# Differential attention with the values as stationary operand, a feature-major head norm, and the output projection inside the attention loop

## The diff under test

The exponentials become the moving operand of the value products and V the stationary one: two matmuls of 512 columns (both maps, 256 queries) per step, accumulated in one PSUM bank with features on partitions. The denominators come from matmuls with 32 columns of ones, on four column tiles of 64 queries each. The ratio -lambda z1/z2 is spread over the partitions by two matmuls and multiplied into the second map; since the head norm removes a common factor, the first map is not divided, and z1 enters with epsilon in the mean square, which is a matmul too. The norm's factor is made on ScalarE by Ln and Exp. The gate projection yields features on partitions, so no transposes are left. The blocks run head by head within a query range, and 28 of the 32 halves (128 rows x 512 columns) of the output projection are done inside the loop, one per 8 steps. The row factor of the final norm moves to GpSimd. The diff, cut; removed lines stand mostly in the functions above.

```diff
 LN_EPS = 1e-5
 LAM_INIT = 0.2
-VW = 130
-NP = NT // 2
-NG_ITERS = 32 * NP
+QB = 256
+NGRP = 32
+NSTEP = 256
+RING = 8
+NIT = 272
...
-    Eb, _ = sb("Eb", [128, 3, 2, 512], BF16, at=Z_at + 16384)
+    Eb, _ = sb("Eb", [128, RING, 2, 512], BF16, at=Z_at)
+    ob, _ = sb("ob", [128, 2, 2, QB], F32, at=Z_at + 16384)
...
+    OB, ZB, CM, OP = PB[:, 0, :], PB[:, 1, 0:128], PB[:, 2, 0:QB], PB[:, 3, :]
+    OUT_MM = [1, 1, 1, 1, 2, 2]
+
+    def out_start(k):
+        return 32 * (k // 4) + 48 + 8 * (k % 4)
+
+    OUT_AT = {out_start(k): k for k in range(28)}
...
         for tt in range(NT):
-            tm_group(96 + tt, 0, tt)
+            fm_group(96 + tt, 0, tt % 4, tt // 4)
...
         def scores(g):
...
+            r, p = g // 8, g % 8
+            h, qb = r % 4, r // 4
             for kp in range(2):
                 kt = 2 * p + kp
                 for j in range(2):
                     ins = pe.matmul(PA[:, 2 * (g % 2) + j, kp * 256:(kp + 1) * 256],
                                     lhsT=KT[64 * j:64 * j + 64, h, kt * 128:(kt + 1) * 128],
...
+                                    rhs=QT[64 * j:64 * j + 64, h, qb * QB:(qb + 1) * QB], start=True, stop=True,
                                     skip_group_check=True)
             ins.then_inc(s_sc, 1)
 
+        def zsum(g):
+            r, p = g // 8, g % 8
+            if p == 0 and r >= 1:
+                pe.wait_ge(s_zo, 5 * (r - 1) + 3)
+            for kp in range(2):
+                for c in range(4):
+                    ins = pe.matmul(ZB[32 * c:32 * c + 32, :], lhsT=onesz[:],
+                                    rhs=Eb[:, g % RING, :, kp * 256 + 64 * c:kp * 256 + 64 * c + 64],
+                                    start=(p == 0 and kp == 0), stop=(p == 7 and kp == 1), tile_position=(0, 32 * c),
+                                    skip_group_check=True)
+            if p == 7:
+                ins.then_inc(s_z, 1)
+
+        def ratio_rows(r):
+            pe.wait_ge(s_zo, 5 * r + 5)
+            if r >= 1:
+                pe.wait_ge(s_rst, 2 * (r - 1) + 1)
+            pe.matmul(CM, lhsT=ones32[:], rhs=cm[:, r % 2, 0, :, :], start=True, stop=False)
+            pe.matmul(CM, lhsT=ones32[:], rhs=cm[:, r % 2, 1, :, :], start=False, stop=True).then_inc(s_c, 1)
+
+        def mean_square(r):
+            pe.wait_ge(s_om, 2 * r + 1)
+            pe.wait_ge(s_sq, r + 1)
+            pe.wait_ge(s_zm, 2 * r + 2)
+            pe.matmul(CM, lhsT=onesm[:], rhs=sq[:, r % 2, :], start=True, stop=False)
+            pe.matmul(CM, lhsT=ones32[:], rhs=z1m[:, r % 2, :, :], start=False, stop=True).then_inc(s_ms, 1)
+
         def pv(g):
...
+            r, p = g // 8, g % 8
+            h = r % 4
+            if p == 0 and r >= 1:
+                pe.wait_ge(s_od, r)
             for kp in range(2):
...
+                ins = pe.matmul(OB.rearrange("p (j q) -> p j q", j=2), lhsT=Vg[:, 2 * p + kp, h, :],
+                                rhs=Eb[:, g % RING, :, kp * 256:(kp + 1) * 256],
+                                start=(p == 0 and kp == 0), stop=(p == 7 and kp == 1))
             ins.then_inc(s_pv, 1)
+
+        def out_mm(k, ft, acc):
+            t, hf = k // 2, k % 2
+            ins = pe.matmul(acc, lhsT=yT[:, ft, t * 128:(t + 1) * 128], rhs=wout[:, ft, hf * 512:(hf + 1) * 512],
+                            start=(ft == 0), stop=(ft == 7))
+            if ft == 7:
+                ins.then_inc(s_po, 1)
 
         pe.wait_ge(s_add, 32)
         pe.wait_ge(s_ya, 12)
         scores(0)
         scores(1)
         pe.wait_ge(s_ya, 16)
...
+        pe.wait_ge(s_mem, 6)
+        for i in range(NIT):
+            b, ph = i // 8, i % 8
+            if i < NSTEP:
+                pe.wait_ge(s_e, i + 1)
+            if i + 2 < NSTEP:
+                scores(i + 2)
+            if ph == 1 and 1 <= b <= NGRP:
+                ratio_rows(b - 1)
+            if i < NSTEP and ph >= 1:
+                if ph == 1:
+                    zsum(i - 1)
+                zsum(i)
+            if ph == 0 and 1 <= b <= NGRP:
+                pv(i - 2)
+                pv(i - 1)
+            if ph == 5 and 1 <= b <= NGRP:
+                mean_square(b - 1)
+            if ph == 3 and b < NGRP:
+                pv(i - 3)
+                pv(i - 2)
+            if ph >= 4 and b < NGRP:
+                pv(i - 2)
+            if 8 * b in OUT_AT and ph < 6:
+                k = OUT_AT[8 * b]
+                if ph == 0:
+                    pe.wait_ge(s_y, 4 * (k // 4) + 4)
+                    if k == 0:
+                        pe.wait_ge(d_wout, 16)
+                    else:
+                        pe.wait_ge(s_res, k)
+                for ft in range(sum(OUT_MM[:ph]), sum(OUT_MM[:ph + 1])):
+                    out_mm(k, ft, OP)
+        pe.wait_ge(s_y, 31)
+        for k in range(28, 32):
+            for ft in range(7):
+                out_mm(k, ft, PA[:, k - 28, :])
+        pe.wait_ge(s_y, 32)
+        for k in range(28, 32):
+            out_mm(k, 7, PA[:, k - 28, :])
...
-            act.activation(out=Gt[:, i, :], in_=PA[:, i % 4, :], func=AF.Silu).then_inc(s_g, 1)
+            act.activation(out=sgb[:, i % 4, i // 4 * 512:(i // 4 + 1) * 512], in_=PA[:, i % 4, :],
+                           func=AF.Silu).then_inc(s_g, 1)
...
+        def head_factor(r):
+            rb = r % 2
+            act.wait_ge(s_ms, r + 1)
+            if r >= 2:
+                act.wait_ge(s_y1, r - 1)
+            act.activation(out=rst[:, rb, :], in_=CM, func=AF.Ln).then_inc(s_rst, 1)
+            act.wait_ge(s_rst, 2 * r + 1)
+            act.activation(out=rst[:, rb, :], in_=rst[:, rb, :], func=AF.Exp, scale=-0.5).then_inc(s_rst, 1)
+
+        def row_square(t):
+            act.wait_ge(s_res, 2 * t + 2)
+            if t > 0:
+                act.wait_ge(s_f, t)
             act.activation(out=junk5[:], in_=rbuf[:, t % 3, :], func=AF.Square,
                            accum_out=small[:, SS5 + t:SS5 + t + 1]).then_inc(s_f, 1)
...
+        act.wait_ge(s_sil, NGR)
+        for i in range(NIT):
+            b, ph = i // 8, i % 8
+            if i < NSTEP:
+                act.wait_ge(s_sc, i + 1)
+                if i >= RING:
+                    act.wait_ge(s_pv, i - RING + 1)
+                act.activation(out=Eb[:, i % RING, :, :], in_=PA[:, 2 * (i % 2):2 * (i % 2) + 2, :], func=AF.Exp,
+                               scale=0.125).then_inc(s_e, 1)
+            if ph == 6 and 1 <= b <= NGRP:
+                head_factor(b - 1)
+            if ph == 7 and OUT_AT.get(8 * b, 0) % 2 == 1:
+                row_square(OUT_AT[8 * b] // 2)
+        row_square(14)
+        row_square(15)
...
+        def z_ops(r):
+            rb = r % 2
+            dve.wait_ge(s_z, r + 1)
+            dve.reciprocal(out=zr2[:, rb, :], in_=ZB[:, 64:128]).then_inc(s_zo, 1)
+            if r >= 2:
+                dve.wait_ge(s_zm, 2 * (r - 2) + 1)
+            dve.tensor_copy(out=z1c[:, rb, :], in_=ZB[:, 0:64]).then_inc(s_zo, 1)
+            dve.wait_ge(s_zo, 5 * r + 1)
+            dve.scalar_tensor_tensor(out=cz[:, rb, :], in0=ZB[:, 0:64], scalar=neglam, in1=zr2[:, rb, :],
+                                     op0=ALU.mult, op1=ALU.mult).then_inc(s_zo, 1)
+            dve.wait_ge(s_zo, 5 * r + 3)
+            czb = cz[:, rb, :].unsqueeze(1).to_broadcast([128, 4, 64])
+            dve.tensor_tensor(out=cm[:, rb, 0, :, :], in0=czb,
+                              in1=colv[:, MK:MK + 4].unsqueeze(2).to_broadcast([128, 4, 64]),
+                              op=ALU.mult).then_inc(s_zo, 1)
+            dve.wait_ge(s_zo, 5 * r + 4)
+            for c in range(4):
+                ins = dve.tensor_tensor(out=cm[32 * c:32 * c + 32, rb, 1, c, :], in0=cz[32 * c:32 * c + 32, rb, :],
+                                        in1=cm[32 * c:32 * c + 32, rb, 0, c, :], op=ALU.subtract)
+            ins.then_inc(s_zo, 1)
+
         def drain(r):
...
             dve.wait_ge(s_pv, 8 * r + 8)
...
+            dve.tensor_copy(out=ob[:, r % 2, :, :], in_=OB.rearrange("p (j q) -> p j q", j=2)).then_inc(s_od, 1)
+
+        def mix(r):
+            rb = r % 2
+            dve.wait_ge(s_c, r + 1)
+            dve.wait_ge(s_od, r + 1)
+            dve.tensor_tensor(out=t2[:, rb, :], in0=CM, in1=ob[:, rb, 1, :], op=ALU.mult).then_inc(s_om, 1)
+            dve.wait_ge(s_om, 2 * r + 1)
+            dve.tensor_tensor(out=oo[:, rb, :], in0=t2[:, rb, :], in1=ob[:, rb, 0, :], op=ALU.add).then_inc(s_om, 1)
+
+        def head_scale(r):
+            rb = r % 2
+            dve.wait_ge(s_rst, 2 * r + 2)
+            if r >= 2:
+                dve.wait_ge(s_y, r - 1)
+            dve.scalar_tensor_tensor(out=y1[:, rb, :], in0=oo[:, rb, :], scalar=small[:, HG:HG + 1],
+                                     in1=rst[:, rb, :], op0=ALU.mult, op1=ALU.mult).then_inc(s_y1, 1)
...
+        def residual(k, acc):
+            t, hf = k // 2, k % 2
+            dve.wait_ge(s_po, k + 1)
             dve.wait_ge(d_x[t % 4], 16 * (5 + t // 4))
             if t >= 3:
```

(151 more changed lines are left out.)

62 lines of the change are left out of this document (8 added, 54 removed).

## The program it belongs to

```python
h = rmsnorm(x, norm_g)                       # x: (8, 2048, 1024)
p = h @ w_in                                 # 3584 columns: a_val, a_glu, a_gate, q, k, v, b_gate
y_a = conformer_conv_branch(a_val, a_glu, ...) * silu(a_gate)
# 4 heads; q and k have two maps of 64 features per head, v has 128
s1 = q1 @ k1.T * 64 ** -0.5
s2 = q2 @ k2.T * 64 ** -0.5
w = softmax(s1) - lam * softmax(s2)
o = rmsnorm(w @ v, head_g) * (1 - lam_init)  # norm over the 128 features of a head
y_b = o * silu(b_gate)
x = x + concatenate([y_a, y_b]) @ w_out      # 1024 -> 1024
return rmsnorm(x, final_norm_g)
```

## Where the time went without the edit

| | |
|---|---|
| median of 3 runs | 622.23 us |
| the profiled execution's own time | 624.59 us |
| its span on the slowest core | 623.5 us |
| TensorE (PE) busy | 565.8 us, 91% |
| ScalarE (ACT) busy | 371.9 us, 60% |
| VectorE (DVE) busy | 244.5 us, 39% |
| GpSimd (POOL) busy | 179.5 us, 29% |
| exponentials, 256 instructions | 235.7 us busy |
| mean granted TensorE clock, core 0 | 0.983 |

### Its profile

The page is one execution under the profiler, slowest core; times in us unless marked ns, Lnnn a source line. Parts: engine busy times, 40 slices in busy tenths (PEclk is TensorE's granted clock), DMA queues, the critical chain, the costliest instruction groups (busy, mean ns, idle before and its releaser), DMA issues.

```text
span 623.5 us, 13414 instructions; the slowest of 8 cores (612.2 to 623.5 us)
## 1 busy us (share of the span) xinstructions
PE 565.8 (91%) x4850; PEld 305.4 (49%) x4880; DVE 244.5 (39%) x402; ACT 371.9 (60%) x497; POOL 179.5 (29%) x186
## 2 busy tenths in 40 slices
PE   1785999999999899979899999999999999989884
PEld 0343444444444344434466666666666666644331
DVE  1554312100657798395612222222222222235556
ACT  2535211143323222466299999999999999954333
POOL 2223000000998676260002332333322222220000
PEclk9997999999999989999989999999999999999998
DMA  8796645141200080001550000000000000018884
GB/s 161 218 189 169 172 120 107 34 85 19 50 1 0 2 123 13 2 0 29 163 116 2 2 2 3 3 3 1 3 2 3 2 2 3 2 33 229 240 253 191
DMA packets 14671, 42.86 MB, mean 69 GB/s; under 512 B 2832, under 2 KB 6928, under 8 KB 13328
## 3 DMA queue, kind: packets, MB, share of 16 engines
q1 hardware_dynamic: 11056, 30.40, 16.4%
q0 software_dynamic: 3264, 11.54, 10.9%
q10 hardware_dynamic: 288, 0.07, 0.0%
HBM read 43.04 MB, written 8.39 MB: 82 GB/s over the span
## 4 chain that ended last, share of the span: by engine, by line
ACT 34%; PE 34%; DMA 12%; issue 8%; DVE 5%; POOL 4%; SPq 1%; ACTq 1%; DVEq 0%; POOLq 0%
ACT Eb L417 32%; PE PA L190 17%; PE PB L243 5%; DMA xs<-x 5%; DMA out<-rbuf 5%; POOL QT L649 4%; PE PA L197 3%; PE PA L342 3%; DMA lam<-lk 2%; DVE rbuf L599 1%; PE PA L278 1%; PE PB L278 1%; SPq L719 1%; DVE cT L543 1%; PE PB L307 1%
## 5 line engine op out<-in xcount | busy, mean ns | idle before, releaser
L417 ACT ACTIVATE Eb<-PA 128x1024 bf16<-128x1024 f32 x256 | 235.7, 1121 | 2.2 <-PE PA L291 2.0
L307 PE MATMUL PB<-Vg,Eb 128*128 128x129 bf16 x2048 | 162.1, 223 | 0.3 <-ACT Eb L417 0.3
L307 PEld LDWEIGHTS PB<-Vg,Eb 128*128 128x128 bf16 x2048 | 117.6, 98 | 55.0 <-issue 54.9
L190 PE MATMUL PA<-hT,wsl 128*128 128x512 bf16 x628 | 142.5, 379 | 1.5 <-ACT thb L384 0.8
L291 PE MATMUL PA<-QT,KT 64*128 64x256 bf16 x1024 | 101.6, 273 | 3.0 <-DVE hT L551 2.6
L190 PEld LDWEIGHTS PA<-hT,wsl 128*128 128x128 bf16 x640 | 62.1, 98 | 76.1 <-issue 1.8
L197 PE MATMUL PA<-wsl,hT 128*128 128x512 bf16 x249 | 60.6, 392 | 9.2 <-DMA wsl<-w_in 3.4
L564 DVE RECIPROCAL small<-PB 128x4 f32<-128x4 f32 x32 | 5.8, 183 | 159.2 <-PE PB L307 151.1
L342 PE MATMUL PA<-wout,hT 128*128 128x512 bf16 x250 | 56.3, 379 | 6.2 <-DVE rbuf L593 5.9
L678 POOL TENSOR_TENSOR at_t<-at_o 128x512 f32<-128x512 f32 x16 | 16.6, 1040 | 153.0 <-DVE at_o L572 153.0
L291 PEld LDWEIGHTS PA<-QT,KT 64*128 64x128 bf16 x1024 | 36.4, 93 | 31.8 <-issue 5.1
(11 more groups left out here) (77 smaller groups left out, 512.8 us busy)
## 6 DMA issues: line engine op xcount, KB each, us to landing
xs<-x SPq DMA_DIRECT2D x32, 512.0 KB, 6.2
out<-rbuf SPq DMA_DIRECT2D x16, 512.0 KB, 5.7
wsl<-w_in POOLq DMA_DIRECT2D x7, 1024.0 KB, 12.9
u<-uT SPq DMA_DIRECT2D x32, 64.0 KB, 2.0
wpw<-w_pw POOLq DMA_DIRECT2D x4, 512.0 KB, 11.2
wout<-w_out POOLq DMA_DIRECT2D x1, 2048.0 KB, 15.2
cosT<-c_cos SPq DMA_DIRECT2D x1, 1024.0 KB, 13.5
sinT<-c_sin SPq DMA_DIRECT2D x1, 1024.0 KB, 20.8
```

The costliest lines, as they stand in the source:

```text
L190: ins = pe.matmul(PA[:, g % 4, :], lhsT=wsl[:, slot, dt, col * 128:(col + 1) * 128], rhs=hT[:, dt, tc * 512:(tc + 1) * 512], start=(dt == ...
L307: ins = pe.matmul(PB[:, 2 * st + q2, j * 256:j * 256 + 129], lhsT=Eb[:, g % 3, j, kp * 256 + q2 * 128:kp * 256 + (q2 + 1) * 128], rhs=Vg[: ...
L417: act.activation(out=Eb[:, g % 3, :, :], in_=PA[:, 2 * (g % 2):2 * (g % 2) + 2, :], func=AF.Exp, scale=0.125).then_inc(s_e, 1)
```

## A guess before measuring

The prediction took TensorE to bound the attention loop after the change: 309.5 us up to the loop, 317 us in it and 25 us after it gave 652 us, range 603 to 698.

## On the chip

Change in run time: +15.2%.

The changed kernel takes 716.98 us, the median of 4 runs (716.33 to 718.16), against 621.61 us for the kernel before, whose median a fourth run brought down from 622.23: a ratio of 1.152 with a 95% interval of 1.145 to 1.159. It is slower by 15%; the forecast was 652 us.

What follows compares the result with a forecast made beforehand.

Steps and rivals of the forecast that it cites:

- TensorE as the limit after the change: Attention loop: TensorE needs 1.24 us x 256 = 317 us, against 235 us before, and sets the end; ScalarE follows.
- The rival of the forecast: Attention loop: column tiles overlap fully, shape changes hide, ScalarE stays the limit; 600 us; faster by over 1% given 0.26.
- Column tiles at once: Denominators in the loop: eight 128-column matmuls per step, 0.11 us if four run at once, 0.44 if none; 0.20 taken.
- 0.99 us for a step of scores, denominators and value products: TensorE per loop step: 0.33 us scores, 0.20 us denominators and 0.46 us value products.
- 0.25 us per step for the output, ratio and mean-square matmuls: TensorE in the loop: output projection 49 us plus ratio and mean-square matmuls 14 us, spread over 256 steps.
- the forecast of 317: TensorE's time in the attention loop: 1.24 us per step x 256 steps = 317 us.
- That is what sets the end: Attention loop: TensorE's 317 us set its end, with ScalarE following.
- After the loop, 25 us: After the loop, 77 us shrink to about 25: four output halves (7 us), last block's chain, last rows' norm and stores.
- Moving the projection: Output projection inside the loop: adds 28 x 8 x 0.22 = 49 us to TensorE; four halves (7 us) stay after it.

## Looking back

### Why the prediction was right in direction and far too low in size

**The main cause.** The change put more work on TensorE in a loop in which TensorE had little room left. In the loop before, TensorE was busy for 235.9 of 237.9 us and ScalarE for 235.7; after the change TensorE is busy for 339.8 of 380.1 us. With every exponential cut to half its columns, ScalarE's load fell from 285 to 183 us and the kernel still took 715.2 us, against 717.0. With the denominator matmuls of seven steps in eight left out, TensorE's busy time fell by 53 us and the kernel took 679.1 us. About 104 of the loop's 142 us of growth are TensorE's busy time and 38 are its waits; 49.6 us come back after the loop; the span went from 623.5 to 716.0 us.

Where the 104 us come from is an estimate, from the matmuls in the two loop windows at 0.215 us per 512 columns and 0.11 us per change of tile shape. The output matmuls add 45 us, the denominators 27, the ratio and mean-square matmuls 13, and 748 changes of tile shape in place of 507 add 27, while the value products stream as much as before: 110 us. By the same count the loop before held 221 us of TensorE's own work, so some 15 of its 238 us were room that its busy time does not show.

**TensorE as the limit after the change: right.** The rival of the forecast, 600 us with ScalarE still setting the pace, needed changes of tile shape that hide. They don't: scores stream in 0.21 us and hold TensorE for 0.32 from start to start, denominators stream in 0.11 and hold 0.23, value products 0.43 and 0.54. Doing two steps' denominators and value products together, with the same matmuls but 15 in place of 24 shape changes per block, took 24 us off TensorE's busy time and 16 us off the kernel (701.0 us). The Trainium skill says in "TensorEngine Tiling (Array Packing)", section "Key Properties", that a change of the tiling mode, not of the tile alone, drains TensorE; the trace agrees in that each such change costs about 0.11 us by these slots (0.09 by the 24 us, for 281 changes fewer in the loop), and the four column tiles of the denominators, one shape, follow one another without one.

**Column tiles at once: right.** The forecast set 0.20 us per step for the denominators, near the case in which four column tiles run together. They do: eight further matmuls cost 0.11 us, and with the shape change a step's denominators hold 0.23 us.

**0.99 us for a step of scores, denominators and value products: too low.** It was 1.09 us. The term that failed was the value products, set at 0.46 us, their streaming and next to nothing for the change back to scores; they hold 0.54 us. The forecast counted three changes of tile shape per step and priced two.

**0.25 us per step for the output, ratio and mean-square matmuls: too low in the same way.** It took their streaming only. They also bring some three shape changes per block, since in some steps they stand between denominators and scores with no value products beside them. In all, the loop's 748 changes at 0.11 us make 82 us, where the forecast held two per step, 56 us; the difference of 26 us covers the 23 us by which TensorE's busy time (340 us) exceeded the forecast of 317.

**"That is what sets the end": the step that cost most.** The forecast set the loop equal to TensorE's own time and its waits at nothing, as the loop before nearly had it. TensorE stood still for 40 us. Of that, 20 us were the wait for the ratio: at each block's start VectorE needs some 2.7 us from the denominators to it, and TensorE arrives after one step. In the 12 blocks where a 1.28 us final norm stands ahead on VectorE this cost 14 us, in 8 others 6. With the ratio one step later and the final norm behind the mix the kernel took 699.5 us, 17.5 less, at the same TensorE busy time. Another 16 us were scores waiting for an exponential that stood behind other work on ScalarE: 11 of them came in 12 waits that follow a row square of the final norm (1.06 us) as well as the head norm's two passes (Ln and Exp), 4 in 13 waits that follow the two passes alone. So moving the final norm into the loop brought waits on two engines. The waits (40 us) and TensorE's own time (23 us) make up nearly all of the 64 us between 652 us and the span of 716.

**After the loop, 25 us: right.** It took 27.8 us, in place of 77.4.

**Moving the projection: a swap, hardly a gain.** The forecast charged its 49 us to the loop, and rightly: with the projection put back behind the loop the kernel took 723.0 us (720 to 726), against 717.

**What stays open.** Here the waits could not be added up ahead. With the ratio two steps later and two steps' denominators and value products done together the kernel took 693.6 us where the sum of own time and remaining waits gave 662 to 674. With seven eighths of the denominator matmuls left out as well, it took 688.7 us where 627 to 647 were expected, and was slower than with that cut alone (679.1). There TensorE and ScalarE are loaded alike, 281 and 282 us, in a loop of 348, and part of the wait had only moved: with the later ratio TensorE waited 25.0 us for GpSimd's square, a step further down the same chain. Which order of work would let both engines run through, as the loop before does, was not tried.

### What to carry to other kernels

Before moving work into a loop, look whether its engine has room there: in this loop, where two engines were nearly full, 49 us of matmuls moved in from the tail gained some 6 us. Count a mixed sequence of matmuls by start-to-start slots, streaming plus the price of every change of tile shape, and add the waits of each new chain across engines, here 40 us, with the place in the order where its result is needed. When work is then cut from the fuller engine until the next one has the same load, expect part of it to return as waits: here 15 of 53 us.

### What the runs showed of the hardware that was not expected

GpSimd's square of 128 x 256 values took 0.61 us in the changed kernel, as here:

```profile
510.80 0.61 POOL L755 TENSOR_TENSOR sq<-oo 128x256 bf16<-128x256 f32 x1 [2.69 <-DVE oo L629]
```

With the ratio later and two steps' work done together it once started 0.23 us after VectorE's 1.28 us final norm (two tensors read from SBUF), took 1.52 us and ended 0.47 us after the norm. All 13 squares of that run that overlapped a norm took 1.52 us, the 19 others 0.61, and the norm took 1.28 us either way. In the changed kernel it is GpSimd's gate product that meets the norm, with 1.58 us in 13 blocks and 0.67 in the others:

```profile
504.97 1.28 DVE L652 SCALAR_TENSOR_TENSOR rbuf<-rbuf,small,fgB 128x1024 f32<-128x1024 f32 x1
505.20 1.58 POOL L760 TENSOR_TENSOR hT<-y,sgb 128x256 bf16<-128x256 f32 x1 [6.11 <-DVE y L636]
```

The Trainium skill, "SBUF — State Buffer", section "SBUF: two separate sides", says that a VectorE instruction with two SBUF inputs and a GpSimd one that reads SBUF take a shared pair of ports as an exclusive lock; the longer square and gate product agree with that. With the ratio later and two steps' work together TensorE waited 8.2 us for the 13 long squares.

Two engines with equal loads of 281 and 282 us needed 348 us in one order of work, while the loop before ran two at 236 us each in 238. In the loop before each step is like the next; whether that is the reason was not tested.
